# RWKV-7 and S5 decoder layer: five small moves at the waits of a kernel that TensorE fills

### Which function is being tuned?

```python
x = x + 0.5 * swiglu(rmsnorm(x, g_ffn1), ffn1_gate, ffn1_up, ffn1_down)
proj = rmsnorm(x, g_mix) @ w_in
gates = sigmoid(proj[..., RWKV_COLS + S5_WIDTH:])
y_a, wkv = rwkv7_branch(f_mix, wkv0, p)      # S = S*w + sa*b + v*k per token, o = S r
y_b, s5r, s5i = s5_branch(u, xr0, xi0, p)
merged = gates[..., :D_MODEL] * (y_a @ w_a_up) + gates[..., D_MODEL:] * (y_b @ w_b_up)
x = x + merged @ w_out
x = x + 0.5 * swiglu(rmsnorm(x, g_ffn2), ffn2_gate, ffn2_up, ffn2_down)
y = rmsnorm(x, g_final)
```

### What does the change do?

Five independent edits. The first tile of x comes in two parts, 344 columns over ScalarE's queue and 688 over SyncE's, behind the first weight tile. The wait for the second set of banks moves from in front of the RWKV's turns to the first turn's scores. On VectorE the decayed keys of the next turn stand behind the last level's copy, and no longer ahead of it. The first two units of the output projection run k 0 to 5 of both, and then k 6 and 7 of both. The thirds of the last block have 430, 344 and 258 tokens, and no longer 344 each. (The waits for the first tile's semaphore count one transfer more wherever it is used again.)

```diff
@@ ffn_block, ScalarE @@
-                act.wait_ge(g.x_in[k], 16)
+                act.wait_ge(g.x_in[k], 16 if k else 32)
...
@@ build, first loads @@
         unit(0)
+        sp.dma_start(g.x[:, 0, BLK:TOK], a["x"][:, 0, BLK:TOK]).then_inc(g.x_in[0], 16)
         odd_x((1, 3, 5))
...
         act.dma_start(g.vec[:, :], a["vec"]).then_inc(g.s5_in, 16)
-        for k in range(0, DT, 2):
+        act.dma_start(g.x[:, 0, 0:BLK], a["x"][:, 0, 0:BLK]).then_inc(g.x_in[0], 16)
+        for k in range(2, DT, 2):
...
@@ s5_block, TensorE @@
+    g.set1_free = use[1] + (GATES + WT + DT) // 2 + 1
...
-            for j in range(2):
-                pe.wait_ge(g.set_free[j], use[j] + (GATES + WT + DT) // 2 + 1)
+            pe.wait_ge(g.set_free[0], use[0] + (GATES + WT + DT) // 2 + 1)
...
@@ rwkv_programs, TensorE @@
         def scores(c, p):
...
+            if c == 0 and p == 0:
+                pe.wait_ge(g.set_free[1], g.set1_free)
...
@@ rwkv_programs, VectorE @@
                 key_norm(p)
-                decayed(p)
             if q is not None:
                 level(q, 5)
             if last:
                 sample_t(3)
             if p is not None and not last:
+                decayed(p)
                 inverse_decayed(p)
                 bonus(p)
...
@@ merge_block, TensorE @@
-            with pe.Fori(0, DT // 2 - 1) as i:
+            for h, ks in enumerate((range(DT - 2), range(DT - 2, DT))):
                 for j in range(2):
-                    product(pe, g, i, 2, uo + j, DT, j, use_o[j], 1, part(g.mhi), part(g.mlo),
-                            (g.m_split, lambda i, k: k + 1))
+                    if h == 0:
+                        pe.wait_ge(g.w_split, uo + j + 1 + WSLOTS)
+                        pe.wait_ge(g.set_free[j], use_o[j] + 1)
+                    for k in ks:
+                        pe.wait_ge(g.m_split, k + 1)
+                        for w, x, first in ((g.whi, g.mhi, True), (g.whi, g.mlo, False), (g.wlo, g.mhi, False)):
+                            for b in range(NBLK):
+                                last = pe.matmul(g.ps[:, 3 * j + b, 0:BLK], w[:, (uo + j) % 2, k * P:(k + 1) * P],
+                                                 part(x)(k, b), start=k == 0 and first,
+                                                 stop=k == DT - 1 and w is g.wlo)
+                    if h:
+                        last.then_inc(g.unit_done, 1)
+            with pe.Fori(0, DT // 2 - 2) as i:
+                for j in range(2):
+                    product(pe, g, i, 2, uo + 2 + j, DT, j, use_o[j] + 1, 1, part(g.mhi), part(g.mlo))
...
@@ the last block and the final norm @@
-TPB = BLK // SS
+LAST_TOK = (0, 430, 774, TOK)
...
-                        last = pe.matmul(last_acc(g, u), w[:, n * P:(n + 1) * P], x[:, c * BLK:(c + 1) * BLK],
+                        last = pe.matmul(last_acc(g, u, c), w[:, n * P:(n + 1) * P], x[:, third(c)],
...
+def third(c):
+    return slice(LAST_TOK[c], LAST_TOK[c + 1])
...
-        for j in range(TPB * c, TPB * (c + 1)):
+        for j in range(third_sums(c).start, third_sums(c).stop):
...
-            v.scalar_tensor_tensor(x, x, g.vec[:, V_GF + k:V_GF + k + 1], g.ps[:, 2 + c, 0:BLK], ALU.mult, ALU.mult)\
+            v.scalar_tensor_tensor(x, x, g.vec[:, V_GF + k:V_GF + k + 1], g.ps[:, 2 + c, 0:third_len(c)], ALU.mult, ALU.mult)\
```

More of the change, by code:

```diff
@@ L2792, in update @@
     def update(v, n):
-        v.wait_ge(g.x_in[n], 32)
+        v.wait_ge(g.x_in[n], 32 if n else 48)
         v.wait_ge(g.unit_done, uo + n + 1 + WSLOTS)
@@ L3326, in _ @@
             if u < DT:
-                v.wait_ge(g.x_in[k], 48)
+                v.wait_ge(g.x_in[k], 48 if k else 64)
             elif b:
@@ L3557, in down_acc, with third_len, third_sums, last_acc @@
     return g.ps[:, b:b + 3, 0:BLK]
-def last_acc(g, u):
-    return g.ps[:, 5 - 5 * (u % 2), 0:BLK]
+def third(c):
+    return slice(LAST_TOK[c], LAST_TOK[c + 1])
+def third_len(c):
+    return LAST_TOK[c + 1] - LAST_TOK[c]
+def third_sums(c):
+    return slice(LAST_TOK[c] // SS, LAST_TOK[c + 1] // SS)
+def last_acc(g, u, c):
+    return g.ps[:, 5 - 5 * (u % 2), 0:third_len(c)]
 def build(nc, a, o):
@@ L3625, in build @@
     n1 = g.norms + 1
-    def third(c):
-        return slice(c * BLK, (c + 1) * BLK)
     def final_act(act):
@@ L3637, in final_act @@
                     act.wait_ge(g.ssum_step, DT * n1 + q - 1)
-                act.activation(g.tmp2[:, q % 2, 0:BLK], g.xd[:, k, third(c)], ACT.Square).then_inc(g.sq_ready, 1)
+                act.activation(g.tmp2[:, q % 2, 0:third_len(c)], g.xd[:, k, third(c)], ACT.Square).then_inc(g.sq_ready, 1)
                 if c and k == DT - 1:
@@ L3651, in add_square @@
             v.wait_ge(g.sq_ready, DT * n1 + q + 1)
-            total, sq = g.ssum2[:, third(c)], g.tmp2[:, q % 2, 0:BLK]
+            total, sq = g.ssum2[:, third(c)], g.tmp2[:, q % 2, 0:third_len(c)]
             if k == 0:
@@ L3660, in factors @@
             v.wait_ge(g.norm_ss, n1 + 1 + c)
-            x, y, t = (g.small[0:SS, a, TPB * c:TPB * (c + 1)] for a in range(3))
-            st.do(v.tensor_copy(x, g.ps[0:SS, 6, TPB * c:TPB * (c + 1)]))
+            x, y, t = (g.small[0:SS, a, third_sums(c)] for a in range(3))
+            st.do(v.tensor_copy(x, g.ps[0:SS, 6, third_sums(c)]))
             rsqrt(v, st, y, x, t, 1.0 / D, NORM_EPS)
@@ L3678, in final_dve @@
                 x = g.xd[:, k, third(c)]
-                v.scalar_tensor_tensor(x, last_acc(g, u), 0.5, x, ALU.mult, ALU.add).then_inc(g.set_free[u % 2], 1)
+                v.scalar_tensor_tensor(x, last_acc(g, u, c), 0.5, x, ALU.mult, ALU.add).then_inc(g.set_free[u % 2], 1)
                 if k:
@@ L3699, in factors_pe @@
         pe.wait_ge(g.rstd_small, n1 + 1 + c)
-        for j in range(TPB):
+        for j in range(third_len(c) // SS):
             last = pe.matmul(g.ps[:, 2 + c, j * SS:(j + 1) * SS],
-                             g.small[0:SS, 1, TPB * c + j:TPB * c + j + 1].to_broadcast([SS, P]), g.ident[0:SS, 0:SS],
+                             g.small[0:SS, 1, LAST_TOK[c] // SS + j:LAST_TOK[c] // SS + j + 1].to_broadcast([SS, P]), g.ident[0:SS, 0:SS],
                              start=True, stop=True)
```

### What does the profiler show before the change?

One profiled execution on the slowest core, in us unless ns is written; L12 is line 12 of the kernel. 1 busy time (PEld: TensorE's weight loads), 2 busy tenths in 40 slices (PEclk: granted clock), 3 DMA queues, 4 the chain that ended last, 5 costly groups with the idle time before them and its releaser, 6 DMA issues. The chain is left out here.

```text
span 2461.8 us, 50035 instructions
## 1 busy us (share of the span) xinstructions
PE 2415.3 (98%) x21418; PEld 2363.9 (96%) x21418; DVE 1282.6 (52%) x1843; ACT 579.2 (24%) x1084; POOL 1057.5 (43%) x604
## 2 busy tenths in 40 slices
PE   8999999999999999999998999999999999999998
PEld 8999999999999999999997888899999999999998
DVE  5851871671336255552466766566754444453225
ACT  4000010010011000011336676412433333341001
POOL 3434444334444344422340000254686868775550
PEclk9999999999999899999999999999999999999999
DMA  3111211211114432633451100072121212153211
GB/s 141 43 53 50 75 62 51 69 52 59 52 37 177 100 95 86 177 87 105 147 189 59 33 18 19 30 252 92 69 100 64 94 62 92 63 186 106 75 52 69
DMA packets 93733, 211.94 MB, mean 86 GB/s; under 512 B 16464, under 2 KB 42704, under 8 KB 92816
## 3 DMA queue, kind: packets, MB, share of 16 engines
q1 hardware_dynamic: 67184, 157.96, 19.7%
q10 hardware_dynamic: 26400, 51.82, 6.6%
HBM read 154.39 MB, written 54.20 MB: 85 GB/s over the span
## 5 line engine op out<-in xcount | busy, mean ns | idle before, releaser
L179 POOL TENSOR_TENSOR whi<-wraw,small 128x1024 fp32r<-128x1024 f32 (+3 forms) x136 | 232.5, 1710 | 846.0 <-PE ps L213 772.3
L213 PE MATMUL ps<-hhi,whi 128*128 128x344 f32 x1848 | 396.5, 323 | 0.0
L213 PE MATMUL ps<-hlo,whi 128*128 128x344 f32 x1848 | 393.2, 321 | 0.0
L213 PE MATMUL ps<-hhi,wlo 128*128 128x344 f32 x1848 | 391.3, 320 | 0.0
L182 POOL TENSOR_TENSOR wlo<-wraw,whi 128x1024 fp32r<-128x1024 f32 (+3 forms) x136 | 332.2, 2443 | 10.7
L213 PEld LDWEIGHTS ps<-hlo,whi 128*128 128x128 f32 x1848 | 313.8, 190 | 0.0
L213 PEld LDWEIGHTS ps<-hhi,whi 128*128 128x128 f32 x1848 | 310.9, 189 | 1.9 <-issue 0.7
L213 PEld LDWEIGHTS ps<-hhi,wlo 128*128 128x128 f32 x1848 | 309.2, 189 | 0.0
L3476 PE MATMUL ps<-t_hi,whi 128*128 128x258 f32 x704 | 143.8, 286 | 3.0 <-ACT ffn_gate L3383 1.0
L3476 PE MATMUL ps<-t_lo,whi 128*128 128x258 f32 x704 | 142.2, 283 | 0.0
L534 ACT ACTIVATE tmp<-tmp 128x1032 f32<-128x1032 f32 x22 | 23.5, 1068 | 504.2 <-DVE tmp L455 487.8
(11 more groups left out here) (511 smaller groups left out, 5052.2 us busy)
## 6 DMA issues: line engine op xcount, KB each, us to landing
wraw<-ffn_up SPq DMA_DIRECT2D x44, 512.0 KB, 3.3
wraw<-ffn_down SPq DMA_DIRECT2D x40, 384.0 KB, 3.1
wraw<-ffn_up SPq DMA_DIRECT2D x11, 1024.0 KB, 4.9
weights_raw_b<-ffn_up SPq DMA_DIRECT2D x11, 1024.0 KB, 4.8
a_spilled<-ffn_gate SPq DMA_DIRECT2D x18, 516.0 KB, 2.7
a_raw<-a_spilled SPq DMA_DIRECT2D x18, 516.0 KB, 4.0
wraw<-w_mix SPq DMA_DIRECT2D x18, 512.0 KB, 3.4
gates<-gate_out ACTq DMA_DIRECT2D x16, 516.0 KB, 2.9
```

Of the source, the lines that this page charges most:

```text
L179: pool.tensor_tensor(g.whi[:, s, 0:n], g.wraw[:, s, 0:n], g.zero.to_broadcast([P, n]), ALU.add).then_inc(g.w_hi, 1)
L213: last = pe.matmul(g.ps[:, 3 * bank_set + b, 0:BLK], w[:, s, k * P:(k + 1) * P], x(k, b), start=(k == 0 and first), stop=(k == kt - 1 and ...
```

### How fast was the old version?

| | |
|---|---|
| time, median of three runs | 2463.25 us (2461.17 to 2464.54) |
| profiled execution: its time, its span | 2463.62 us, 2461.8 us |
| TensorE matmul busy | 2415.3 us (98%) |
| VectorE, GpSimd, ScalarE busy | 1282.6 us (52%), 1057.5 us (43%), 579.2 us (24%) |
| mean granted TensorE clock | 0.993 |
| first matmul begins | 9.04 us |
| RWKV turns | about 1293 to 1600 us |
| output projection, from its first unit | 1649.59 us: 432 matmuls in 68.44 us, 9 of them (1.42 us) for one k of a unit |
| last matmul of the last down block ends | 2447.6 us |

### What happened to the run time?

Run time stayed within half a per cent, up by 0.20%.

The changed kernel takes 2466.86 us (median of twelve runs, 2464.17 to 2471.89), the kernel before 2462.72 us (twelve runs beside them, 2458.67 to 2467.61): the ratio is 1.0020, with an interval of 1.0012 to 1.0028. It is 4.1 us slower; the forecast was 3.3 us faster.

What follows compares the result with a forecast made beforehand. TensorE, busy 98% of the span, was taken as the bound, so only its waits and both ends could give: -1.8 - 0.9 - 0.7 + 1.9 - 1.8 = -3.3 us, 2460.0 us; range 2456.5 to 2463.2 us.

Steps and rivals of the forecast that it cites:

- its term for the turns: RWKV turns: of 4.9 us waiting at the last level's copy in seven turns, 0.7 us less, from the first turns.
- wait about as long: RWKV turns: with the decayed keys behind the copy, TensorE would wait at the third score about as long instead.
- The wait in front of the turns: RWKV's first turn: lora matmuls, 1.0 us, fit into the 1.7 us wait for the second bank set: 0.9 us less.
- The output's first units: Output projection: no wait to remove; GpSimd splits the third unit's weights too late, so TensorE waits about 1.9 us more.
- The end: Last block: broadcast (2.0 us) and scaling (4.0 us) fall by a quarter, with 0.3 us in front: 1.8 us less.
- The start: First tile of x: in two parts it lands some 2 us sooner, the first unit shifts with it: 1.8 us less.

### Why was the prediction wrong?

**The main cause of the loss is the decayed keys' place on VectorE.** With that edit alone the kernel took 2466.0 us where the kernel before took 2462.0; with that edit alone undone in the changed kernel, 2463.5. A turn of the RWKV grew from 35.77 to 36.28 us, 3.6 us over the seven distances between the eight turns, of 4.1 us in all. The forecast added four gains and one loss up to 3.3 us less; its term for the turns was -0.7 us, and they took 3.6 us more.

**The step that failed** is the reading that TensorE would "wait about as long" at the next scores as it had waited at the copy, so that the move would cost nothing and the first turns would give 0.7 us. The mechanism was seen: VectorE goes from the last level's copy through its factors, the bonus and the norms to the next scores with only one gap, of 1.1 us, so what is put behind the copy beyond that gap delays the scores. The size of the delay was not worked out: the prediction's own numbers, 1.9 us of keys less the 1.1 and the 0.55, leave 0.25 us a turn. In the traces the copy starts 0.55 us earlier, the stretch behind it grows from 8.88 to 9.93 us, and the scores come 0.50 us later in the turn. The prediction gave its delay away to slack that is not there. In the kernel before, VectorE ends its second score at 1434.81 + 2.60 = 1437.41 us and TensorE begins the fourth, which waits for it, at 1437.54, 0.13 us later. In the changed kernel, where TensorE is seen to wait there, the same distance is 0.11 us (1432.74 + 2.60 = 1435.34, then 1435.45). Both engines arrived together at the fourth score; what looked like slack was the third, where VectorE idled 0.35 us for TensorE.

**The 4.9 us of waiting at the copy, in seven turns, were real, but two chains ran through the same turn.** With VectorE's norms shortened by 1.0 us per turn (one Newton step left out), the move made the kernel 3.5 us faster; the shortening without the move left it within its interval (2461.1 against 2461.9 us). Each edit alone brings nothing or a loss, both together bring the gain: TensorE's chain and VectorE's were about equally long before, and a gain on one needs the other shortened.

**Visible waits understate it.** In one turn TensorE's idle time at these points went from 0.69 us to 0.56 + 0.24 us, 0.11 us more, while the turn grew by 0.5 us; its busy time over the whole span is 2415.3 us before and 2415.6 after. Part of the rest is overlap: before, the fourth score began at 1437.54 us, while the third still counted as busy until 1437.71; after, the fourth begins 1.37 us behind the third and no longer 0.97, 0.40 us more, of which only 0.24 is listed as a wait. The Trainium skill, "Perfetto Trace Analysis", section "Identifying the Most-Contended Engine", says that matmul busy time is not a good measure of how close a kernel is to roofline, because pipelined matmuls look smaller in a trace. Here busy time does not show a loss of 0.5 us a turn either; the distance between equal points of two turns does.

**The wait in front of the turns did not move.** The lora matmuls were to use the 1.7 us wait for the second set of banks, for 0.9 us. They began 0.38 us behind VectorE's last S5 operation before the change and 0.27 us behind it after. TensorE's program waits there for a second signal, that the RWKV's start matrices are set; VectorE's program raises it behind the same operation. The trace has this signal at 1290.0 us, and the lora begins at 1290.10, although the list of waits calls the wait "issue". The error was to take the releaser that the list names for the only one. That this signal is what holds the lora follows from the program and this order of events; moving it was not tried.

**The output's first units were right.** No wait for the merged tiles was there to remove, and the third unit's weights came late: 1.9 us predicted, 2.03 us in the trace. With those units whole again the wait was gone, though the median (2466.6 us) does not resolve it.

**The end was half right.** Behind the last matmul 1.7 us were saved, of 1.8 us predicted: the broadcast fell from 2.01 to 1.58 us and the scaling from 3.96 to 3.24. But the last block's matmuls and sums took 72.69 us (2377.58 to 2450.27) in place of 71.34, and 1.35 us of that gain went. The sums and broadcasts of the longer thirds, which move in between the matmuls, are larger there (ten matmuls each for the first third, eight before), and TensorE waits 0.52 us for the second third's last sum, with fewer columns of the third behind it to cover VectorE's scaling. The prediction took the matmuls in front for unchanged. This part is read from the two traces; no run has the thirds alone.

**The start was right in kind.** The first tile's copy begins at 5.83 us and no longer at 7.83, for a predicted 1.8 us. The base was a late one, though: in the three other kernels with the old load it begins at 7.30 to 7.70 us, in the two others with the new load at 5.96 and 6.02, so the copy gains 1.3 to 1.7 us. Not all of it reaches TensorE: the last three matmuls of the first unit begin at 20.88 to 21.41 us in the three kernels with the new load and at 21.46 to 22.80 in the four with the old one, 1.0 us earlier on average, and in two of the three TensorE waits 0.6 and 0.8 us for VectorE there, which it does in none of the four. That average is rough: within the first unit three matmuls go from 1.06 to some 0.64 us, at 11 us in one execution and at 15 in another.

The terms as measured are about -1.0 to -1.7 (start), -0.1 (lora), +3.6 (turns), +2.0 (output) and -0.3 (end), some +3.5 to +4.2 us in all, against 4.1 us in the medians.

### What carries over to other kernels?

When an engine that is busy nearly always waits for a second engine at one point of a loop, follow the second engine from there to the next point where they meet, and add up what it does on the way: work moved behind the point is paid at the next one, unless it has idle time there. Measure such a loop by the distance between equal points of two turns. Before a wait is moved, look in the program for every signal it stands on, since the one that the list of waits names need not be the one that ends the wait.

### What did the runs show of the hardware?

The granted clock of TensorE falls to its lower level in the middle of the kernel while the engine is fully busy. At 841 us the kernel before had just gone from matmuls of 344 columns to 128 of 16 columns (from 838.89 us), and it stayed at the lower of the two levels (1.2 and 2.4 GHz) for nearly all of the next 14 us (mean 0.51 from 841 to 855 us), into matmuls of 344 columns again. The changed kernel was at the lower level from about 843 to 849 us (mean 0.50) and back at the higher one by 850. The same 128 matmuls took 11.72 us in the one and 8.87 in the other. The executions of the kernel before spread over 10 us (2457.64 to 2467.93), and over the same runs the mean clock goes from 0.994 to 0.991. One pair of profiled executions so showed 1.0 us of a difference of 4.1 us in the medians: a pair has to be read stage by stage, with the clock beside it.

GpSimd's wait in the S5 branch changed from kernel to kernel without an edit there: TensorE waited 1.3 us in all for its splits before the branch's first output units in the kernel before, 2.6 us in the changed one, but also 2.3 us in the kernel with the keys' move alone and 2.5 us in the one with the shorter root alone. The low part of that split took 3.15 us before and 4.43 us after, beside VectorE operations with two inputs in SBUF. The Trainium skill, "SBUF — State Buffer", section "Who interferes with whom", says that such VectorE instructions contend with GpSimd instructions that read SBUF; the two durations agree with it, but no run here takes VectorE's work away.
